# A hybrid encoder step on eight cores: late w_ada quarters used at other groups, and a reordered start (squares, Ln table, h_lo)

**Profile.** One profiled execution on the slowest core, in us unless ns is written; L12 is line 12 of the kernel. 1 busy time (PEld: TensorE's weight loads), 2 busy tenths in 40 slices (PEclk: granted clock), 3 DMA queues, 4 the chain that ended last, 5 costly groups with the idle time before them and its releaser, 6 DMA issues.

```text
span 527.8 us, 9086 instructions; the slowest of 8 cores (520.3 to 527.8 us)
## 1 busy us (share of the span) xinstructions
PE 471.3 (89%) x3257; PEld 409.3 (78%) x3257; DVE 214.1 (41%) x458; ACT 163.1 (31%) x442; POOL 59.0 (11%) x41
## 2 busy tenths in 40 slices
PE   0658989499999899999999999889799999999993
PEld 0326778398888888898888756579799999999992
DVE  1356549605551111232120374733546565551111
ACT  2464463204222221302303133442143434340001
POOL 0040023200200111132333301000000000000000
PEclk9977999699999999999999997999999999999998
DMA  8999101535647354470425212928987878784001
GB/s 231 332 310 339 48 2 41 158 121 168 233 127 237 116 200 119 160 240 1 149 91 170 103 39 62 320 89 261 358 297 250 260 252 274 245 256 151 1 1 47
DMA packets 25420, 90.50 MB, mean 171 GB/s; under 512 B 3228, under 2 KB 6256, under 8 KB 24096
## 3 DMA queue, kind: packets, MB, share of 16 engines
q1 hardware_dynamic: 24896, 88.67, 51.2%
q0 software_dynamic: 480, 1.24, 0.6%
HBM read 88.05 MB, written 1.85 MB: 170 GB/s over the span
## 4 chain that ended last, share of the span: by engine, by line
PE 77%; DVE 7%; DMA 6%; ACT 5%; issue 3%; SPq 1%; DVEq 0%; ACTq 0%
PE PS L517 32%; PE PS L511 6%; PE PS L512 6%; PE PS L513 6%; DMA x_T<-x_t 3%; PE PS L787 3%; PE PS L539 3%; PE PS L788 3%; PE PS L789 3%; DVE conv_acc L1112 2%; PE PS L824 2%; PE PS L505 2%; DMA weights_raw<-weights 2%; PE PS L843 1%; DMA w_ada_late<-w_ada 1%
## 5 line engine op out<-in xcount | busy, mean ns | idle before, releaser
L517 PE MATMUL PS<-ffn_in,tail_weights 128*128 128x150 f32 x704 | 92.1, 293 | 2.4 <-DVE ffn_in L1340 2.4
L517 PEld LDWEIGHTS PS<-ffn_in,tail_weights 128*128 128x128 f32 x704 | 91.5, 192 | 2.9 <-issue 2.9
L511 PE MATMUL PS<-h_hi,weights_hi 128*128 128x348 f32 x240 | 81.8, 341 | 4.0 <-DVE h_lo L1068 4.0
L512 PE MATMUL PS<-h_lo,weights_hi 128*128 128x348 f32 x240 | 78.6, 327 | 0.0
L513 PE MATMUL PS<-h_hi,weights_lo 128*128 128x348 f32 x240 | 78.4, 327 | 0.0
L1643 POOL TENSOR_TENSOR weights_lo<-weights_raw,weights_hi 128x1024 fp32r<-128x1024 f32 x18 | 45.5, 2529 | 193.8 <-ACT weights_hi L1397 193.8
L511 PEld LDWEIGHTS PS<-h_hi,weights_hi 128*128 128x128 f32 x240 | 46.4, 193 | 17.0 <-issue 17.0
L512 PEld LDWEIGHTS PS<-h_lo,weights_hi 128*128 128x128 f32 x240 | 46.6, 194 | 0.0
L513 PEld LDWEIGHTS PS<-h_hi,weights_lo 128*128 128x128 f32 x240 | 46.3, 193 | 0.0
L517 PE MATMUL PS<-g_T,tail_weights 128*128 128x148 f32 x352 | 45.4, 289 | 0.0
L517 PEld LDWEIGHTS PS<-g_T,tail_weights 128*128 128x128 f32 x352 | 44.7, 190 | 0.0
(11 more groups left out here) (269 smaller groups left out, 622.4 us busy)
## 6 DMA issues: line engine op xcount, KB each, us to landing
tail_weights<-weights SPq DMA_DIRECT2D x74, 512.0 KB, 5.0
w_ada_late<-w_ada SPq DMA_DIRECT2D x32, 512.0 KB, 4.9
weights_raw<-weights SPq DMA_DIRECT2D x28, 512.0 KB, 6.2
w_ada<-w_ada SPq DMA_DIRECT2D x4, 2048.0 KB, 26.0
x_T<-x_t SPq DMA_DIRECT2D x4, 1044.0 KB, 12.9
k_cache_T<-k_cache_t SPq DMA_DIRECT2D x1, 1024.0 KB, 6.1
v_cache_rows<-v_cache SPq DMA_DIRECT2D x1, 1024.0 KB, 9.6
x_own_T<-x_t SPq DMA_DIRECT2D x1, 600.0 KB, 13.3
```

Of the source, the lines that this page charges most:

```text
L511: pe.matmul(out, wh[:, ws], hi, start=start, stop=False)
L512: pe.matmul(out, wh[:, ws], lo, start=False, stop=False)
L517: return pe.matmul(out, raw_slot(n)[:, i * P:(i + 1) * P], v, start=start, stop=stop)
```

**Starting point.**

| | before |
|---|---|
| time, median of 3 runs | 529.24 us (528.79 to 530.05) |
| profiled execution, its own time | 529.35 us |
| its span on the slowest core | 527.8 us (cores 520.3 to 527.8) |
| mean granted TensorE clock of the cores | 0.963 to 0.976 |
| TensorE busy (PE) | 471.3 us, 89% of the span |
| TensorE weight load busy (PEld) | 409.3 us, 78% |
| VectorE busy (DVE) | 214.1 us, 41% |
| ScalarE busy (ACT) | 163.1 us, 31% |
| GpSimd busy (POOL) | 59.0 us, 11% |
| chain that ended last | PE 77%, DVE 7%, DMA 6%, ACT 5%, issue 3% |

**Computes.**

```python
mod = (silu(c) @ w_ada + b_ada)            # (.., 6 * 1024): shift, scale, gate, twice
sh_m, sc_m, g_m, sh_f, sc_f, g_f = split(mod, 6)
h = rmsnorm(x, norm_mix_w) * (1.0 + sc_m) + sh_m
z, xbc, dt, q, k, v = split(h @ w_in)
xbc = silu(causal_dwconv(xbc))
...                                        # SSD scan | differential attention
x = x + g_m * (concat(y_ssd, y_att) @ w_out)
h = rmsnorm(x, norm_ffn_w) * (1.0 + sc_f) + sh_f
x = x + g_f * conv_ffn(h, w_up, w_down)
y = rmsnorm(x, final_norm_w)
```

**Modification.** The squares of the last x tile move from ScalarE to VectorE, and ScalarE runs an Ln on one column after the fourth square, behind the Silu of the condition. The constants are loaded behind the first two x pieces, and the feature columns behind all four. VectorE's order in the first stage changes: h_lo of tiles 0 and 1 is made between the normalizations, and what belongs to a later chunk is put one step earlier or later. The first 20 entries of the table of late quarters change: the first use goes from group 8 to group 10, the following ones are at smaller distances, and the requests of some quarters move behind a later weight unit.

```diff
--- before.py
+++ after.py
@@ -377,9 +377,9 @@
                 e.wait_ge(sem(raw_sem(n)[0]), raw_sem(n)[1])
 
         LATE = range(4 * NLATE)
-        LATE_BEHIND = [5] * 5 + [6] * 2 + [7] * 3 + [8] * 9 + [9] + [10] + [11] * 3 + [14] * 3 + [15] + [17] * 4
-        LATE_AFTER = [8, 9, 10, 11, 11, 12, 13, 13, 14, 15, 15, 16, 17, 18, 19, 20,
-                      20, 21, 22, 22, 25, 26, 27, 28, 30, 31, 32, 32, 33, 35, 35, 36]
+        LATE_BEHIND = [5] * 3 + [6] * 2 + [7] * 2 + [8] * 12 + [9] + [10] + [11] * 3 + [14] * 3 + [15] + [17] * 4
+        LATE_AFTER = [10, 11, 11, 12, 13, 13, 14, 15, 15, 16, 17, 17, 18, 19, 20, 20,
+                      21, 21, 22, 22, 25, 26, 27, 28, 30, 31, 32, 32, 33, 35, 35, 36]
         SSD_STATE_AT = {23 + j: j for j in range(7)}
 
         def mod_chunk(c):
@@ -438,10 +438,11 @@
                 sp.dma_start(LA[i % 3][:, :, :], piece.rearrange("p (k n) -> p k n", k=4)).then_inc(sem(f"ada_in{i % 3}"), 16)
 
             sp.dma_start(CIN[:, :, :], a["c_t"]).then_inc(sem("cond_in"), 16)
-            sp.dma_start(CONST[:, :], const_dram[:, :]).then_inc(sem("cond_in"), 16)
-            sp.dma_start(COL[:, :], a["cols"]).then_inc(sem("cond_in"), 16)
             for i in range(4):
                 sp.dma_start(XT[:, 2 * i:2 * i + 2, :], a["x_t"][:, 2 * i:2 * i + 2, :]).then_inc(sem(f"x_in{i}"), 16)
+                if i == 1:
+                    sp.dma_start(CONST[:, :], const_dram[:, :]).then_inc(sem("cond_in"), 16)
+            sp.dma_start(COL[:, :], a["cols"]).then_inc(sem("cols_in"), 16)
 
             def setup(dst, src):
                 sp.dma_start(dst, src).then_inc(sem("setup_in"), 16)
@@ -485,7 +486,7 @@
             sp.wait_ge(sem("proj"), NPROJ)
             sp.dma_start(KC[:, :, :], a["k_cache_t"]).then_inc(sem("caches_in"), 16)
             sp.dma_start(VC[:, :, :], a["v_cache"]).then_inc(sem("caches_in"), 16)
-            sp.dma_start(XO[:, :, :], a["x_t"][:, :, F0:T]).then_inc(sem("x_own_in"), 16)
+            sp.dma_start(XO[:, :, :], a["x_t"][:, :, F0:T]).then_inc(sem("x_in3"), 16)
             for n in range(U_OUT + RING, U_OUT + 3 * RING):
                 unit_in(n)
 
@@ -517,7 +518,7 @@
                 return pe.matmul(out, raw_slot(n)[:, i * P:(i + 1) * P], v, start=start, stop=stop)
 
 
-            pe.wait_ge(sem("cond_in"), 48)
+            pe.wait_ge(sem("cond_in"), 32)
             for j in range(4):
                 pe.wait_ge(sem("sq_pair"), j + 1)
                 for g in range(3):
@@ -1012,8 +1013,14 @@
             ch(ve.memset(YZ[:, :, :], 0.0))
 
             for j in range(4):
-                ve.wait_ge(sem("sq"), 2 * j + 2)
                 A, B = SQ[2 * (j % 2)], SQ[2 * (j % 2) + 1]
+                if j == 3:
+                    ve.wait_ge(sem("x_in3"), 16)
+                    ve.wait_ge(sem("sq_used"), 2)
+                    step(ve, ve.tensor_tensor(B[:, :], XT[:, KT - 1, :], XT[:, KT - 1, :], ALU.mult), "dve_step")
+                    ve.wait_ge(sem("sq"), KT - 1)
+                else:
+                    ve.wait_ge(sem("sq"), 2 * j + 2)
                 mark(ve.tensor_tensor(A[:, :], A[:, :], B[:, :], ALU.add), "sq_pair")
 
             def setup_rows():
@@ -1028,6 +1035,7 @@
                 ve.wait_ge(sem("bias_vec"), 1)
                 mark(ve.tensor_copy(BVEC[:, :], PS[0:NH, 7, 128:512]), "bias_vec_out")
 
+            ve.wait_ge(sem("cols_in"), 16)
             ve.wait_ge(sem("x_sd"), 1)
             def x_norm(k):
                 mark(ve.tensor_tensor(XT[:, k, :], XT[:, k, :], RST[:, :], ALU.mult), "x_normed")
@@ -1075,18 +1083,19 @@
             ada_row(0)
             x_norm(0)
             mods(0)
-            for k in range(1, 4):
-                x_norm(k)
+            x_norm(1)
             mod_lo(0)
+            x_norm(2)
+            mod_lo(1)
             for c in range(1, ADA_FIRST):
-                mod_lo(2 * c - 1)
                 ada_row(c)
+                x_norm(2 * c + 1)
+                mods(c)
                 if c < ADA_FIRST - 1:
                     x_norm(2 * c + 2)
-                mods(c)
+                mod_lo(2 * c)
                 if c < ADA_FIRST - 1:
-                    x_norm(2 * c + 3)
-                mod_lo(2 * c)
+                    mod_lo(2 * c + 1)
             setup_rows()
             mod_lo(KT - 1)
 
@@ -1320,7 +1329,7 @@
             mark(ve.scalar_tensor_tensor(out=YR[:, 4:8, :], in0=OT[:, :, :], scalar=V("subln"), in1=RS[:, 2:6, :],
                                          op0=ALU.mult, op1=ALU.mult), "y_raw")
 
-            ve.wait_ge(sem("x_own_in"), 16)
+            ve.wait_ge(sem("x_in3"), 32)
             for d in range(KT):
                 ve.wait_ge(sem("out"), d + 1)
                 for c0, c1, c in ((0, SMP0, 0), (SMP0, F, 1)):
@@ -1401,14 +1410,16 @@
                 ch(ac.activation(out, sums, ACT.Ln, bias=C("eps"), scale=1.0 / n))
                 mark(ac.activation(out, out, ACT.Exp, scale=-0.5), name)
 
-            ac.wait_ge(sem("cond_in"), 48)
-            ac.wait_ge(sem("ct_zero"), 1)
-            mark(ac.activation(CT[:, :, COND0:COND0 + 2], CIN[:, :, :], ACT.Silu), "cond_silu")
-            for k in range(KT):
+            for k in range(KT - 1):
                 ac.wait_ge(sem(f"x_in{k // 2}"), 16)
                 if k >= 4:
                     ac.wait_ge(sem("sq_used"), k // 2 - 1)
                 mark(ac.activation(SQ[k % 4][:, :], XT[:, k, :], ACT.Square), "sq")
+                if k == 3:
+                    ac.wait_ge(sem("cond_in"), 32)
+                    ac.wait_ge(sem("ct_zero"), 1)
+                    mark(ac.activation(CT[:, :, COND0:COND0 + 2], CIN[:, :, :], ACT.Silu), "cond_silu")
+                    mark(ac.activation(STAT[:, 31:32], C("eps"), ACT.Ln), "act_step")
             ac.wait_ge(sem("sq_used"), 4)
             rstd(RST[:, :].rearrange("p (g n) -> p g n", g=3), PS[:, 0:3, 0:TG], D, "x_sd")
             w_hi(0)
```

**Outcome.** New time over old: 0.986, so faster.

| | before | after |
|---|---|---|
| time | 529.01 us (527.96 to 530.05) | 521.47 and 522.53 us |
| ratio after/before | | 0.986, 95% interval 0.9816 to 0.9904 |
| profiled execution, its own time | 529.35 us | 521.47 us |
| its span on the slowest core | 527.8 us | 519.9 us (cores 514.1 to 519.9) |

Two more executions of the changed kernel, at 547.2 and 547.3 us, had cores of one die at a clock of 0.91 to 0.92 and are left out, as such executions are from every time that follows and such cores from every trace. The kernel became faster by 1.4%, about 7 us; the forecast was 518.5 us, a gain of 10.9 us or 2.1%, with a range of 515.5 to 523.0.

A forecast was written before the change was run, and what follows sets the result against it. TensorE, busy nearly all the time from 42 us on, sets the time through its waits and clock. 2.1 + 10.3 - 1.5 = 10.9 us gained, so 518.5 us, range 515.5 to 523.0.

The forecast's parts named there:

- Step 1: Start, first product with h: shorter chain to h_lo; of some 5 us only TensorE's 2.06 us wait comes back.
- Step 2: First late w_ada quarter: TensorE's 7.5 us wait and 2.8 us from the low clock behind it vanish, 10.3 us.
- Step 3: Quarters 16 to 19 and weight units 10 and 11: closer uses and a later request give 1 to 2 us back.
- The forecast's detailed reason: Weight unit 10's request moves one group later, close to unit 11's 8.07 us transfer; part of 1 to 2 us lost.
- The rival: Four close quarters take 8 us each, TensorE waits 4 us each plus low clock: about 535 us; slower 0.03.
- four close quarters: Late w_ada quarters 16 to 19, used one group later, some with a single group of about 4.0 us after request.

**Why the prediction was right in its direction and too high in its gain.**

**The main cause of the gain.** In the kernel before, TensorE waited for the first late w_ada quarter, 5.3 us or more on every core, 6.2 on the mean and 7.5 us on the slowest, which ran at a clock of 0.58 for 6.7 us behind it. With the use two groups later that wait is gone: decay sums, the last work before the C groups, start 12.2 us sooner on the mean of the cores (147.03 to 134.80), of which the new start alone brings 2.0. With the tables alone the same point came 8.9 us sooner and the kernel took 526.36 us, a ratio of 0.9896. Half of these 12.2 us was given back around the wait for weight unit 11, which took 12.60 us to land instead of 8.07; that is why the kernel gained 7 us and not the 10.9 of the forecast.

**Step 1: of the shorter start, 2.1 us come back.** The mechanism held, and the size nearly. The square pair, the Ln table and the earlier h_lo brought Ln forward by 2.7 us, but TensorE's products with the second w_ada chunk stand ahead of the first product with h, and that chunk lands at about 37 us in both kernels. The wait for it grew from 2.8 to 5.4 us. The first product with h came 1.4 us sooner, the dt product 2.4: later waits of the same stage shrank too (on the slowest cores those for h_lo from 4.0 to 0.3 us in all), and the forecast had counted one of them. The start alone measured a ratio of 0.9932, 3.6 us with an interval of 2.2 to 4.9.

**Step 2: the wait of 7.5 us and 2.8 us of low clock vanish.** It held: 10.3 us were forecast from the slowest core. From the slowest core of one trace to that of the other the decay sums came 14.2 us sooner (148.6 to 134.4), 2.5 of it from the start and 1.1 because two quarters, of 0.57 us of work each, now stand behind that point instead of ahead of it. That leaves 10.6 us; by the same sum it is 8.7 us on the mean of the cores, whose wait had been shorter. TensorE had no gap from 95 to 150 us, at a clock of 1.00. The Trainium skill (TensorE: Matmul & The Clock Gate, Part 1) says that a block sets the array's clock, full or half, by how busy TensorE was lately. The trace agrees at this place: 0.58 behind the wait before, 1.00 where the wait is gone.

**Step 3: 1 to 2 us are given back.** This is the term that was mis-sized: 6.1 us were given back on the mean (12.2 us ahead at the decay sums, 6.1 at the first v product), 8.8 on the slowest core. The forecast had named the right place, the late quarters with a single group between request and use and weight unit 11 behind them, and had taken the 8.07 us that unit 11's transfer took before as a thing that hardly changes. It took 12.60 us. Over the cores the wait for ssd_b_rows, which stands behind unit 11, grew from 1.3 to 3.4 us, and a new wait of 1.4 us for a quarter came; these make 3.5 us. The two quarters moved behind the decay sums make 1.1 us. The low clock that follows the wait (mean clock 0.66 from 168 to 178 us on the slowest core) makes 1.4 us, by what is lost between the first and the last product with ssd_b_rows (7.6 us ahead, then 6.2).

**What makes unit 11 late is bytes, not its own request.** A quarter can be asked for only when the one three before it has been used, so using quarter 14 one group later pushes the request of quarter 17 from behind group 19 to behind group 20. Then quarters 17 and 18, unit 9, quarter 19, unit 10, quarter 20 and unit 11, seven transfers of 512 KB, are asked for within some 7 us (147.6 to 154.6 on the slowest core), in a stretch where the DMA moved 243 GB/s. At that rate 3.7 MB take 15 us; unit 11 had landed 19 us after the first of these requests. Four runs bear on it. With the transfers of quarters 17 to 20 cut to a quarter of their size, and all requests in place, unit 11 was ready at 159.1 instead of 166.7 us, at most 0.9 us of either wait was left on any core, and the ratio was 0.974: the whole gain of the first two steps. With units 9 to 11 asked for first, unit 11 was ready at 160.3 us but TensorE waited 5.7 us for a quarter instead, ratio 0.9871, so another order of the same bytes gains nothing. With the uses of quarters 14 and 16 put back to where they were, so that quarter 17 is asked for a group sooner, the wait for b_rows fell to 1.2 us and the ratio to 0.9761. With 16 alone put back it stayed, 3.5 us and 0.9852. The forecast's detailed reason, unit 10's request moving next to unit 11's, is therefore not the cause by itself: that was undone in this last run without effect. The forecast had also read the table wrongly: of quarters 16 to 19 only 16 is used a group later, and the later use of 14, which it did not name, is the one that moves quarter 17's request. (In all, 16 of the first 17 uses move, not the first 20; quarter 15 stays.) The Trainium skill (DMA: Bandwidth & Descriptors, section on queues, rings and completion order) says that each DMA engine takes up the descriptors of one queue in the order in which they were asked for. The trace agrees: unit 11's transfer grew with the work asked for ahead of it, and shrank when that was cut.

**The rival.** I had written that the time could come out slower if each of four close quarters cost 4 us of waiting, 16 us in all. The waits had that cause but were 1.4 us for the quarters and 2.1 us more for b_rows. Only two of the four, quarters 17 and 19, have a single group between request and use, and each core waited once: core 0 for quarter 17 (2.1 us), core 5 for quarter 19 (1.8 us). My reading, not tested by a run, is that two transfers asked for together overlap in one wait and that the wait lets the following quarter catch up.

**How much is luck.** The direction was forecast with 0.94 and came out, with a gain that is 0.64 of the forecast one. Of the 7.3 us that the spans became shorter on the mean, 1.2 us come from a drop of the clock behind 310 us that three cores of the kernel before had in its profiled execution and no core of the changed kernel; on the slowest core it is 3.2 us. No step of the forecast made this part.

**What to carry to other kernels.**

When a late load is moved away from a wait, look where the next requests of its buffer ring land: each use moved by a group moves the request three loads on by a group. Add up the bytes asked for in that stretch and divide by the rate seen there before you take a transfer's duration from the old trace (here this gives 15 us where 19 were measured, but says at once that 8 are too few); a latency read with four transfers in flight isn't the latency with seven. And where one engine takes inputs in a fixed order, shortening a chain whose result stands behind a transfer lengthens the wait for that transfer (here for the second w_ada chunk, from 2.8 to 5.4 us); what comes back is only what the engine had waited for the chain itself.

**What the runs showed that I had not expected.**

The same DMA share moved fewer bytes in the changed kernel. From 4 us before to 10 us behind the second k group's copy, the eight cores had a DMA share of 0.83 to 0.88 and 277 to 298 GB/s before, and 0.83 to 0.93 and 238 to 277 GB/s after. The sum of bytes asked for doesn't explain a lower rate at the same share: with 1.5 MB less asked for, the rate was 188 to 224 GB/s at a share of 0.69 to 0.78. How much of unit 11's delay this lower rate adds to the bytes isn't separated, and whether the cores, which run closer together in the changed kernel, get in each other's way, stays open.

The clock fell twice with no long wait ahead of it. On core 5 of the changed kernel TensorE was busy for 27.67 of 29 us and then ran 4 us at 0.57; the kernel before, on its slowest core, had 1.00 over those 4 us:

```profile
37.00:66.00 29.00, 27.67 (x168) 20.19 (x169) 17.68 (x22) 15.61 (x20) 0.00 (x0) 0.90 0.61 198
66.00:70.00 4.00, 4.00 (x18) 4.00 (x17) 2.03 (x5) 3.82 (x6) 0.00 (x0) 0.57 0.00 0
```

At full clock these 4 us of work would take 4.00 x 0.57 = 2.3 us. But the start's gain isn't lost by it, since the kernel before had its low clock earlier in the same stage:

```profile
37.00:66.00 29.00, 25.93 (x158) 19.19 (x151) 18.53 (x20) 13.96 (x17) 0.56 (x1) 0.85 0.60 208
```

From 30 to 78 us both kernels have a mean clock of 0.86 to 0.89 on every core.

The other drop lengthened the slowest core of the kernel before. On its cores 4, 5 and 6 the work from the first v product to the first product of the attention weights with v (line 843) takes 78.2 us; on the other five, and on all eight of the changed kernel, it takes 75.0. TensorE's waits from 250 to 350 us are the same on core 6 as on core 0, but core 6 has

```profile
310.00:320.00 10.00, 9.19 (x22) 4.45 (x21) 9.24 (x14) 2.41 (x4) 0.00 (x0) 0.76 0.00 0
320.00:325.00 5.00, 5.00 (x19) 4.05 (x18) 3.41 (x5) 1.88 (x3) 0.00 (x0) 0.80 0.01 2
```

where core 0 has a clock of 1.00. The drop doesn't belong to one kernel: with the uses of quarters 14 and 16 put back, three cores of the profiled execution had it too. What brings the clock down at these two places wasn't looked into.
